# One of two modulation units per recurrence lap summed by VectorE instead of TensorE

## What was changed

Unit 0 of a lap stays with TensorE: `gemv` runs four times a lap and not eight, at other places. Unit 1 is summed by VectorE: `row_step` multiplies one block of 128 rows (128x512 in the slot) by its element of silu(c) and adds it to `macc`, sixteen times a lap, two at each of eight places. The pieces alternate in the ring, two for TensorE and then two for VectorE, and a slot is freed by the engine that read it. Both `adaln_sum` calls move to the end of the lap. The declaration of `row_used` and the calls in the queue's loop are left out below, and context lines are cut.

```diff
--- before.py
+++ after.py
@@ -631,13 +632,17 @@
-            def gemv_pieces(i, ks):
-                for k in ks:
+            def gemv_pieces(i):
+                for k in range(KT):
+                    on_pe = k % 4 < 2
+                    u, kt = 0 if on_pe else 1, 4 * (k // 4) + 2 * (k % 2)
-                        sp.wait_ge(gemv_used, i * (KT // 2) + ((k - NR) // 2 + 1))
-                    u, kt = divmod(2 * k, KT)
+                        if on_pe:
+                            sp.wait_ge(gemv_used, i * 4 + k // 4)
+                        else:
+                            sp.wait_ge(row_used, i * KT + 4 * (k // 4) - (2 if k % 2 == 0 else 0))
@@ -1098,10 +1104,10 @@
-                def gemv_result(u):
+                def gemv_result():
-                        sc.wait_ge(gemv_used, i * (KT // 2) + 4 * (u + 1))
+                        sc.wait_ge(gemv_used, i * 4 + 4)
@@ -1122,7 +1128,6 @@
-                gemv_result(0)
@@ -1133,7 +1138,7 @@
-                gemv_result(1)
+                gemv_result()
@@ -1549,6 +1554,22 @@
+            def row_step(i, kt):
+                k = 4 * (kt // 4) + 2 + kt % 4 // 2
+                src = slots[ph_chunk.raw(k)][:, 512 * (kt % 2):512 * (kt % 2) + 512]
+                if kt % 2 == 0:
+                    v.wait_ge(raw_in[ph_chunk.raw(k)], ph_chunk.landed(i, k))
+                if not at_start(i, kt):
+                    v.wait_ge(row_used, i * KT + kt)
+                if kt == 0:
+                    v.tensor_scalar(macc[:, 0:512], src, cact[:, 0:1], None, ALU.mult).then_inc(row_used, 1)
+                    return
+                if kt == KT - 1 and not at_start(i, 0):
+                    v.wait_ge(mod_summed, ph_chunk.unit(i, -1))
+                v.scalar_tensor_tensor(mfin[:, 512:1024] if kt == KT - 1 else macc[:, 0:512], src, cact[:, kt:kt + 1],
+                                       macc[:, 0:512], ALU.mult, ALU.add).then_inc(row_used, 1)
@@ -1680,14 +1701,23 @@
                             lvl[:, n, :].bitcast(I32).unsqueeze(1).broadcast_to([P, CH, P]),
                             ps[2 + p][:, :].rearrange("p (c s) -> p c s", c=CH)).then_inc(*pr_v.inc(f"u{n}p{p}"))
+                def some(n):
+                    if prep:
+                        for kt in range(2 * n, 2 * n + 2):
+                            row_step(i, kt)
                 if prep:
                     b_k(i)
+                some(0)
                 state(0)
                 decayed(1)
                 masked(0)
+                some(1)
                 state(1)
                 decayed(2)
                 masked(1)
+                some(2)
                 state(2)
                 if prep:
                     v.wait_ge(*pr_pe.at("ln", i))
@@ -1703,6 +1733,7 @@
                         *sc_v.inc("yc"))
                 doubled(1, 0)
                 doubled(1, 1)
+                some(3)
                 if turn:
                     v.wait_ge(*sc_a.at("sd", n_))
                     v.reciprocal(sd8[:, :], sd8[:, :]).then_inc(*sc_v.inc("rd"))
@@ -1724,17 +1755,18 @@
                     v.tensor_tensor(flat(yc), flat(yc), flat(bonv[w]), ALU.add).then_inc(*sc_v.inc("bo"))
                     v.wait_ge(*sc_v.at("bo", n_))
                     v.tensor_tensor(flat(yc), flat(yc), flat(gate[w]), ALU.mult).then_inc(*sc_v.inc("o"))
-                if prep:
-                    adaln_out(ph_chunk, i, 0)
+                some(4)
                 if ahead:
                     decays(i + 1, w)
                 doubled(3, 0)
                 doubled(3, 1)
+                some(5)
                 if ahead:
                     kk_norm(i + 1, w)
                     kk_r(i + 1, w)
                 doubled(4, 0)
                 doubled(4, 1)
+                some(6)
                 if ahead:
                     decay_r(i + 1, w)
                 if turn:
@@ -1743,9 +1775,11 @@
                                     act[:, ds(n_ * 2, 2), 0, :].bitcast(F32), ALU.subtract).then_inc(*sc_v.inc("lo"))
                 if ahead:
                     bonus(i + 1, w)
+                some(7)
                 doubled(5, 0)
                 doubled(5, 1)
                 if prep:
+                    adaln_out(ph_chunk, i, 0)
                     adaln_out(ph_chunk, i, 1)
             chunk_laps(v, chunk_head, chunk_lap)
@@ -1805,15 +1839,19 @@
-                if ph is ph_chunk:
-                    pe.wait_ge(gemv_out, 2 * i + (u + 1))
+                first_col = 0
+                if ph is ph_chunk and u == 0:
+                    pe.wait_ge(gemv_out, i + 1)
+                elif ph is ph_chunk:
+                    pe.wait_ge(row_used, i * KT + KT)
+                    first_col = 512
-                    last = pe.matmul(pmod[:, t:t + 1], mfin[:, t * P:t * P + P], ones[:, 0:1], start=True, stop=True,
+                    last = pe.matmul(pmod[:, t:t + 1], mfin[:, first_col + t * P:first_col + t * P + P], ones[:, 0:1], start=True, stop=True,
@@ -2014,18 +2052,17 @@
                                         src[:, 4 * p + 2 * t:4 * p + 2 * t + 2, :].rearrange("p a s -> p (a s)"), ident)
                 last.then_inc(*name)
-            def gemv(i, u, b):
-                if b == 0 and not at_start(i, ph_chunk.unit0 + u):
-                    pe.wait_ge(mod_written, ph_chunk.unit(i, u - 1))
-                for k in (8 * u + 2 * b, 8 * u + 2 * b + 1):
+            def gemv(i, b):
+                if b == 0 and not at_start(i, ph_chunk.unit0):
+                    pe.wait_ge(mod_written, ph_chunk.unit(i, -1))
+                for k in (4 * b, 4 * b + 1):
                     pe.wait_ge(raw_in[ph_chunk.raw(k)], ph_chunk.landed(i, k))
                 waited(pe)
-                for k in (8 * u + 2 * b, 8 * u + 2 * b + 1):
+                for k in (4 * b, 4 * b + 1):
                     for e in range(2):
-                        kt = (2 * k + e) % KT
-                        g = kt % 4
-                        last = pe.matmul(ps[7][32 * g:32 * g + 32, :], cst[:, kt, :],
+                        g = 2 * (k % 2) + e
+                        last = pe.matmul(ps[7][32 * g:32 * g + 32, :], cst[:, 4 * b + g, :],
                                          slots[ph_chunk.raw(k)][:, 512 * e:512 * e + 512], start=b == 0, stop=b == 3,
                                          skip_group_check=True, tile_position=(0, 32 * g))
                 last.then_inc(gemv_used, 1)
@@ -2171,7 +2208,6 @@
                 solve(1)
                 if prep:
                     by_kk_r("pk0", ps[2], khat, 0, pr_a.at("bt", i))
-                    gemv(i, 0, 0)
                 state_y(1)
                 rhs(2)
                 if prep:
@@ -2179,7 +2215,7 @@
                 solve(2)
                 if prep:
                     by_kk_r("pk1", ps[3], khat, 1, pr_a.at("kt", i))
-                    gemv(i, 0, 1)
+                    gemv(i, 0)
                 state_y(2)
                 rhs(3)
                 if prep:
@@ -2192,11 +2228,9 @@
                                                 rr[q][h, p, c, 0, :], bneg[h, p, c * HD:(c + 1) * HD])
                     last.then_inc(*c_.inc("ln"))
                 solve(3)
-                if prep:
-                    gemv(i, 0, 2)
                 state_y(3)
                 if prep:
-                    gemv(i, 0, 3)
+                    gemv(i, 1)
                 z_mm(1)
                 if turn:
                     pe.wait_ge(*sc_a.at("y", n_))
@@ -2214,29 +2248,25 @@
                     loras(i + 1, turn)
                 u_mm(2)
                 if prep:
-                    adaln_sum(ph_chunk, i, 0)
+                    gemv(i, 2)
                 z_mm(3)
-                if prep:
-                    gemv(i, 1, 0)
                 u_mm(3)
                 if ahead:
                     kk_norms(i + 1)
                 if prep:
-                    gemv(i, 1, 1)
+                    gemv(i, 3)
                 z_mm(4)
                 if ahead:
                     kk_spread(i + 1)
-                if prep:
-                    gemv(i, 1, 2)
                 u_mm(4)
                 if ahead:
                     bonuses(i + 1)
-                if prep:
-                    gemv(i, 1, 3)
                 z_mm(5)
                 if prep:
+                    adaln_sum(ph_chunk, i, 0)
+                u_mm(5)
+                if prep:
                     adaln_sum(ph_chunk, i, 1)
-                u_mm(5)
             chunk_laps(pe, chunk_head, chunk_lap)
             out_proj(2, ph_rwkv_out, 4, sc_v.ended(8))
```

More of the change, by code:

```diff
@@ L401, in trunk @@
         gemv_out = sem("gemv_out")
+        row_used = sem("row_used")
         const_in, c_in, rows_in, x_in, fox_in, lvl_in, lw_in, out_done = (
@@ L648, in _ @@
                 lora_second(i + 1)
-                gemv_pieces(i, range(KT))
+                gemv_pieces(i)
             with sp.Fori(2, ph_chunk.iters - 1) as i:
@@ L652, in _ @@
                 lora_second(i + 1)
-                gemv_pieces(i, range(KT))
```

(6 more changed lines are left out.)

## The program it belongs to

```python
for i in range(DEPTH):                                   # DEPTH = 2
    mod = silu(c) @ mod_w[i] + mod_b[i]                  # c: (1, 2048), mod_w[i]: (2048, 12288)
    sh_m, sc_m, g_m, sh_f, sc_f, g_f = split(mod, 6)
    h = rms_norm(x, norm_g[i, 0]) * (1 + sc_m) + sh_m
    y = fox_attention(h, ...) if i == 0 else rwkv7_time_mix(h, ...)
    x = x + g_m * rms_norm(y, norm_g[i, 1])
    h = rms_norm(x, norm_g[i, 2]) * (1 + sc_f) + sh_f
    x = x + g_f * rms_norm(conv_ffn(h, ...), norm_g[i, 3])

# rwkv7_time_mix: per head (32 heads of 64), frame by frame
sa = state @ kk_t
state = state * w_t - outer(sa, kk_t * a_t) + outer(v_t, k_t)
y_t = state @ r_t
```

## The kernel as it stood

| what | value |
|---|---|
| median of three executions | 3188.09 us (3187.14 to 3192.75) |
| the profiled execution | 3189.45 us, span 3187.7 us |
| TensorE busy | 2888.0 us, 91% of the span |
| VectorE busy | 1970.8 us, 62% |
| ScalarE busy | 1474.7 us, 46% |
| recurrence, 1862 to 2254 us: TensorE busy per 56 us | 48.73 to 52.17 us |
| the same stretch: VectorE busy per 56 us | 21.21 to 27.37 us |
| the same stretch: DMA share | 0.45 to 0.49 |

### One profiled run, no edit

One profiled execution on the slowest core, in us unless ns is written; L12 is line 12 of the kernel. 1 busy time (PEld: TensorE's weight loads), 2 busy tenths in 40 slices (PEclk: granted clock), 3 DMA queues, 4 the chain that ended last, 5 costly groups with the idle time before them and its releaser, 6 DMA issues.

```text
span 3187.7 us, 63222 instructions
## 1 busy us (share of the span) xinstructions
PE 2888.0 (91%) x24254; PEld 2598.9 (82%) x24254; DVE 1970.8 (62%) x2557; ACT 1474.7 (46%) x2011; POOL 136.2 (4%) x160
## 2 busy tenths in 40 slices
PE   2399999899999999985999798989789999999998
PEld 2399999888888899984888677767687888889998
DVE  6877777876666666678564344444337666665434
ACT  0133333466666643348554232322236666665333
POOL 0000000100000000000000221211000000000000
PEclk8599989999999999997999899999799999999999
DMA  8787877756666578872655454444444666655553
GB/s 297 259 279 266 290 262 264 268 170 192 188 191 188 185 241 290 274 238 69 189 178 178 136 172 142 151 159 160 128 144 152 185 186 185 188 184 175 183 172 126
DMA packets 506155, 628.09 MB, mean 197 GB/s; under 512 B 26392, under 2 KB 434824, under 8 KB 505736
## 3 DMA queue, kind: packets, MB, share of 16 engines
q1 hardware_dynamic: 501952, 622.62, 60.6%
q10 hardware_dynamic: 4040, 3.07, 0.3%
HBM read 623.50 MB, written 2.10 MB: 196 GB/s over the span
## 4 chain that ended last, share of the span: by engine, by line
PE 76%; DVE 10%; DMA 7%; ACT 3%; issue 3%; ACTq 0%; DVEq 0%; SPq 0%
PE ps L1799 26%; PE ps L1783 21%; PE ps L1802 13%; PE ps L1979 9%; DMA raw<-in_ffn_w_out 4%; DVE macc L1182 3%; DVE wlo L1161 2%; PE ps L2028 2%; ACT whi L752 1%; PE ps L1825 1%; PE ps L1816 1%; DMA raw<-in_mod_w 1%; DVE mx L1490 1%; PE ps L1889 1%; DMA raw<-in_fox_w_in 1%
## 5 line engine op out<-in xcount | busy, mean ns | idle before, releaser
L1161 DVE TENSOR_TENSOR wlo<-raw,whi 128x1024 fp32r<-128x1024 f32 x792 | 966.6, 1228 | 721.5 <-ACT whi L752 720.5
L752 ACT ACTIVATE whi<-raw 128x1024 fp32r<-128x1024 f32 x792 | 833.0, 1059 | 939.2 <-PE ps L1802 312.9
L1799 PE MATMUL ps<-xs,whi 128*128 128x512 f32 x3328 | 1172.1, 397 | 18.7 <-DVE xs L1245 10.9
L1802 PE MATMUL ps<-xs,wlo 128*128 128x256 f32 x3328 | 935.5, 281 | 0.0
L1799 PEld LDWEIGHTS ps<-xs,whi 128*128 128x128 f32 x3328 | 627.4, 189 | 168.1 <-issue 11.6
L1783 PE MATMUL ps<-act,whi 128*128 128x256 f32 x3840 | 708.5, 287 | 38.6 <-DVE wlo L1161 38.2
L1783 PEld LDWEIGHTS ps<-act,whi 128*128 128x128 f32 x3840 | 608.3, 195 | 45.7 <-DVE wlo L1161 44.9
L1802 PEld LDWEIGHTS ps<-xs,wlo 128*128 128x128 f32 x3328 | 631.9, 190 | 0.0
L1783 PE MATMUL ps<-act,wlo 128*128 128x256 f32 x1920 | 548.7, 286 | 0.0
L1783 PEld LDWEIGHTS ps<-act,wlo 128*128 128x128 f32 x1920 | 374.2, 195 | 0.0
L1182 DVE SCALAR_TENSOR_TENSOR macc<-raw,cact,macc 128x1024 f32<-128x1024 f32 (+1 forms) x252 | 293.0, 1163 | 9.0 <-DMA raw<-in_mod_w 4.2
(11 more groups left out here) (258 smaller groups left out, 3052.8 us busy)
## 6 DMA issues: line engine op xcount, KB each, us to landing
raw<-in_ffn_w_in SPq DMA_DIRECT2D x352, 512.0 KB, 3.6
raw<-in_mod_w SPq DMA_DIRECT2D x288, 512.0 KB, 5.1
raw<-in_ffn_w_out SPq DMA_DIRECT2D x176, 512.0 KB, 4.7
raw<-in_fox_w_in SPq DMA_DIRECT2D x96, 512.0 KB, 5.6
raw<-in_mod_w SPq DMA_DIRECT2D x128, 384.0 KB, 4.9
raw<-in_fox_w_out SPq DMA_DIRECT2D x32, 512.0 KB, 7.2
raw<-in_rwkv_w_r SPq DMA_DIRECT2D x32, 512.0 KB, 4.2
raw<-in_rwkv_w_k SPq DMA_DIRECT2D x32, 512.0 KB, 4.1
```

The costliest lines, as they stand in the source:

```text
L752: sc.activation(whi[:, half, :, :].rearrange("p k n -> p (k n)"), slots[slot], ACT.Copy).then_inc(w_hi, 1)
L1161: v.tensor_tensor(wlo[:, half, :, :].rearrange("p k n -> p (k n)"), slots[slot], whi[:, half, :, :].rearrange("p k n -> p (k n)").bitcast( ...
L1799: pe.matmul(ps[bank + m][:, :], whi[:, half, k, m * P:m * P + P], src[:, kt, :, :].rearrange("p u s -> p (u s)"), start=kt == 0, stop=Fals ...
L1802: last = pe.matmul(ps[bank + m][:, 0:S], wlo[:, half, k, m * P:m * P + P], src[:, kt, 0, :], start=False, stop=kt == KT - 1, skip_group_ch ...
```

## On the chip

The edit cost 3.5% of the run time.

The kernel became slower: 3291.12 us (median of four executions, 3283.18 to 3304.53) against 3187.61 us before, 103.5 us more. The measured ratio is 1.035, with a 95% interval of 1.0325 to 1.0375. So the level of the kernel before is known to some 8 us. The profiled execution has a span of 3281.4 us, 93.7 us more than the one before.

A forecast was written before the change was run, and what follows sets the result against it. The prediction took a chain of waits mostly through TensorE as the bound. Its terms summed to about 9 to 10 us per lap over seven laps, plus a little in the first, some 72 us: 3260 us, range 3222 to 3290.

The forecast's parts named there:

- The main cause: Ahead of the third state update: VectorE's third pair of steps waits for piece 6, 7 to 8 us per lap with the steps.
- the estimate of 6 to 8 us for the landing: Ahead of the third state update: pieces 4, 5 and 6 must land first, 1.5 MB at 297 GB/s being 5.3 us.
- the price of VectorE's other steps: VectorE's lap: steps free where it already waits longer; about 0.9 us added ahead of the reciprocal, 1.4 ahead of the third doubling.
- The two places that were priced: Ahead of the reciprocal and the third doubling, VectorE idled 0.48 us and not at all; steps add about 0.9 and 1.4 us.
- A step was priced at 0.69 us: Each of VectorE's sixteen 128x512 steps a lap takes 0.69 us: 11 us a lap, 1.4 us for two.
- the blocks taken out give back some 2 us: TensorE's lap: the four column-product blocks taken out give back some 2 us.
- up to 34 us as the most to be had: Recurrence: eight laps of four removed 1.06 us blocks give back 34 us at best, 3154 us; chance of faster 0.05.
- the second column sum: End of the lap: the sum now comes after the last product and adds about 1 us.

## Afterwards

### Why the prediction was right in its direction and too low in its time

**The main cause, right and well sized.** The kernel became 103.5 us slower, and more than half of that is one wait. The prediction said that VectorE's third pair of steps would wait in front of the third state update for a piece that the queue may issue only after TensorE's first block, 7 to 8 us per lap with the steps. That is what happens (stretches of a lap are named by VectorE's own operations at their ends): the stretch between the second and third state update went from 5.00 to 13.51 us per lap, 8.5 us more. With that pair moved behind the state update, all else kept, the kernel took 3232.19 us instead of 3291.12: 58.9 us less, and 7.8 us less per lap. With fifteen of the sixteen steps cut to one column and left in place the wait stayed (8.04 us in the lap read), so it comes from the order in which slots are freed and pieces issued, and not from VectorE's load. The size was in part luck: the estimate of 6 to 8 us for the landing counted three pieces at 297 GB/s. In the 6.5 us measured a fourth piece was on its way too, the rate was 390 GB/s for most of the time, and some 2 us passed before in which little was moved.

**The step that failed: the price of VectorE's other steps.** The prediction put about 0.9 us ahead of the reciprocal and 1.4 us ahead of the third doubling on the path, 2.3 us per lap, took the steps at the other places as free, and had no term for TensorE's clock. Cutting fifteen of sixteen steps to one column gave 46.6 us back, 6.4 us per lap in the profile. The two places that were priced came out as said: in the lap read the reciprocal came 0.96 us later after the mean was subtracted (4.30 instead of 3.34 us), and the stretch from the gate to the sum of decays grew by 1.38 us (2.38 to 3.76 us). What was missing lies elsewhere. The narrow steps also gave back 1.0 us per lap between the first and the second state update and 1.1 us between the sum of decays and the next lap, both taken as free. The largest part is the stretch from the subtracted mean to the gate: 3.8 us longer after the change (13.92 to 17.73 us), of which the narrow steps gave back 3.7 us, where 0.9 us was forecast.

There TensorE's clock comes in. Over the middle laps of the recurrence the granted clock was 0.97 of full speed before the change and 0.82 after it, that is, more of the time at 1.2 and less at 2.4 GHz. It was 0.85 with the pair moved alone, 0.85 with narrow steps alone and 0.91 with both. A piece of TensorE's work that the change does not touch shows the price: the products for the next lap's decays and gates, groups of one lap, in the kernel before and then after it (busy us and mean ns of one):

```profile
L1979 PE MATMUL ps<-tg,lw 128*128 128x256 f32 x8 | 2.1, 379 | 0.0
L1979 PE MATMUL ps<-tw,lw 96*128 96x256 f32 x4 | 1.3, 405 | 0.8 <-DVE yc L1713 0.8
```

```profile
L2017 PE MATMUL ps<-tg,lw 128*128 128x256 f32 x8 | 2.9, 506 | 0.0
L2017 PE MATMUL ps<-tw,lw 96*128 96x256 f32 x4 | 2.3, 674 | 0.8 <-DVE yc L1744 0.8
```

The granted clock in this stretch of the changed kernel, 2040.2 to 2052.0 us, was 0.71; in the kernel before, 2053.7 to 2062.0 us, it was 1.00. At its start TensorE waited 1.75 us, up to 2041.70, for VectorE's copy, which stood behind a pair of steps; before the change it was 0.3 us. The Trainium skill, "TensorE: Matmul & The Clock Gate", section "HAM oscillation — how this bites in real kernels", describes short bursts of products that are slowed by the waits for data between them; the fall from 0.97 to 0.82 agrees with it.

The six laps of the changed kernel separate the clock from the steps in this stretch. In five of them the products for the decays ran partly at the lower clock, and the stretch took 18.0 to 18.3 us. In one they ran at 1.00 (2193.4 to 2197.1 us), and the stretch took 15.38 us with the same steps in it:

```profile
2185.65 0.69 DVE L1732 SCALAR_TENSOR_TENSOR yc<-ps,ysb 128x512 f32<-128x512 f32 x1 [4.16 <-PE ps L2017]
...
2201.03 0.93 DVE L1757 TENSOR_TENSOR yc<-yc,gate 128x512 f32<-128x512 f32 x1
```

So in this stretch VectorE's delay is about 1.5 us (15.38 against 13.92) and the lower clock another 2.8 us where it falls. This holds for the stretch only: when TensorE's third block was moved ahead of these products as well, they ran at full clock in every lap and the kernel still took 3230.89 us, against 3232.19 us without that move. How much of the 46.6 us is the clock over the whole lap stays open.

A longer step looks like a further cause and is not one where it shows most. A step was priced at 0.69 us and took 829 ns on average; two steps took 2.54 us beside a GpSimd operation, and 1.53 us elsewhere. But in the kernel before, the same GpSimd operation (2064.83 to 2066.35 us) ran beside VectorE's operation on `sig`, which then took 1.42 us, and 0.42 us after the change. Timeline of VectorE and of GpSimd in the changed kernel, then of VectorE before:

```profile
2054.99 2.54 DVE L1570 SCALAR_TENSOR_TENSOR macc<-raw,cact,macc 128x512 f32<-128x512 f32 x2
2057.45 0.42 DVE L1579 TENSOR_SCALAR sig<-sig 128x512 f32<-128x512 f32 x1
```

```profile
2054.68 1.51 POOL L722 TENSOR_TENSOR kp<-tmpa,rk 128x512 f32<-128x512 f32 x1
```

```profile
2065.21 1.42 DVE L1558 TENSOR_SCALAR sig<-sig 128x512 f32<-128x512 f32 x1
```

The 1.0 us changed its place, and the stretch grew by 1.38 us, about what the pair takes alone. The Trainium skill, "SBUF — State Buffer", section "Who interferes with whom", says that a VectorE instruction with two inputs in SBUF contends with a GpSimd instruction that reads SBUF; these rows agree, 1.0 us more for the pair, though no run took GpSimd's operation away.

**The second step that failed: "the blocks taken out give back some 2 us".** A block of eight products takes 1.06 us, and the kernel before shows such blocks on its chain of waits; from that the prediction took up to 34 us as the most to be had, and 2 us per lap as what would come back. The runs show neither. The kernel before with those four blocks of every lap cut to almost nothing was only 0.18% faster (from 0.44% faster to 0.07% slower), and its profiled laps were 0.9 us longer, not shorter. And the changed kernel with the pair moved and the steps narrowed, so with four blocks fewer and little in their place, was at 1.0029 times the kernel before. A block stood on the chain because the engine was busy then. With the blocks cut, the first to the second state update did become 0.84 us shorter (5.00 to 4.16 us), but from the third update to the subtracted mean the lap lost 1.47 us (7.91 to 9.38 us): the next block waited longer, and the granted clock fell from 0.97 to 0.92.

The forecast was 72 us more, and 103.5 us were measured. Per lap, the terms of the forecast add up to 8.3 to 9.3 us, which the prediction wrote as 9 to 10; measured are 16.6 us. The wait with its pair is 7.8 us (7 to 8 forecast). The other steps are 6.4 us (2.3 forecast). What is left, 2.4 us, is the second column sum less what the blocks gave back (forecast: 1 - 2 = -1 us). So the steps are the largest part of the miss and the missing give-back the next. The time of 3291.12 us lies 1.1 us above the upper end of the range, 3290 us; that small distance means little, since the kernel before by itself was measured 8.5 us apart (3187.61 and 3179.11 us), but the sum was too low by far more than that.

### What to carry to other kernels

When a ring in one in-order queue gets a second reader, ask for each wait of each reader which piece it needs and which earlier piece, freed by the other reader, the queue stands at; a consumer that is quick and early then still waits for the other one's release plus the time to land, here 6 to 8 us. Put such a consumer behind the step that others wait for, never in front of it. And before work is taken from a busy engine, cut that work out for one run: if the time doesn't move, as here, do not count on a gain from doing it elsewhere.

### What the runs showed of the hardware

- Four pieces issued into a drained ring came at the pace of the DMA engines: from 2021.4 to 2025.8 us, while VectorE waited, these moved 390 GB/s at a busy share of 1.03, against 191 GB/s over the whole span. From the first issue at 2019.28 to 2021.4 us it was 82 GB/s. So the wait has two parts, some 2 us until the data flow and some 4 us of full transfer; over the laps the engines had room (a share of 0.37).
- A VectorE step on one column (128x1) still took 0.21 to 0.22 us, where 512 columns took 0.75 us: a narrow step keeps nearly a third of the time of a wide one.
- The slowdown took TensorE's clock with it: 0.97 to 0.82 in the recurrence, while TensorE's busy time over the whole span stayed at 2888.0 and 2886.9 us with 256 products fewer. With blocks only taken out of the kernel before and nothing added, the clock of the recurrence fell too, from 0.97 to 0.92.
